# The second block of a decoder on one core: gate projection with moving tokens, alternating compressed tiles, conv taps moved, token turns spread, last gate block stored in halves

## What was changed

1. **Gate tile.** The weights become the stationary side and the tokens move: 24 matmuls of 512 columns in place of 96 of 24. The sigmoid is taken on 24x512 into `SGB`, PE turns it back with four transposes (`pe_turn_gates`) and ACT copies it to `GT`.
2. **Compressed tiles.** The two key groups, on the lower and the upper 64 partitions and in two banks, alternate from one matmul to the next.
3. **Taps.** 11 taps move from proj2 to NSA, where 23 run in place of 12, 13 in chunk 0 and 10 in chunk 1. In proj2 no tap stands any more between the gate tile's split and the first rotation; four stand behind the second compressed tile's, five behind the last split, ahead of NSA.
4. **Steps in NSA.** The turn, the query and the layer norm's parts move to later steps: the mean from (1, 13) to (2, 0), the square from (2, 13) to (2, 15).
5. **Token move.** Six of the eight chunks of `X` are turned and copied within heads 1, 6 and 7; the copies to `XH` stand between the last early products' copies.
6. **Start of the gates.** PE waits no longer for `x_home`; ACT waits for it ahead of the first write to `AE2`, behind half of the first block.
7. **Last gate block.** It is stored in two halves of 2 MB, the first behind half of its groups; the split of the first expert weights is divided around the last copy. `GM` is fetched with two DMAs a step: five pieces of 256 bytes and two of 128 bytes for each partition.

```diff
@@ pe_gate_tile, pe_turn_gates, pe_proj2
-    WH = c.WH[tile.p][:, :DC * 24].rearrange("p (k c) -> p k c", k=DC)
-    WL = c.WL[tile.p][:, :DC * 24].rearrange("p (k c) -> p k c", k=DC)
+    for k in range(DC):
+        own = slice(k * 24, k * 24 + P)
+        last = mm3(c, c.PB[:, tile.b, :], c.WH[tile.p][:, own], c.WL[tile.p][:, own], c.XH[:, k, :], c.XL[:, k, :],
+                   k == 0, k == DC - 1)
+    last.then_inc(c.sem("tile_done"), 1)
+def pe_turn_gates(c, pe, tile):
+    pe.wait_ge(c.sem("sigmoids"), 5)
     for tb in range(QB):
-        for k in range(DC):
-            last = mm3(c, c.PB[:, tile.b, tb * 24:tb * 24 + 24], c.XH[:, k, tb * P:tb * P + P],
-                       c.XL[:, k, tb * P:tb * P + P], WH[:, k, :], WL[:, k, :], k == 0, k == DC - 1)
-    last.then_inc(c.sem("tile_done"), 1)
...
-            for g in range(2):
-                rows = slice(g * HD, g * HD + HD)
-                for r in range(16):
-                    win = slice(half * 16 + r, half * 16 + r + 16 * (N_WIN - 1) + 1, 16)
-                    last = mm3(c, c.PB[:N_WIN, b + g, :P], c.KCH[rows, kv, win], c.KCL[rows, kv, win],
-                               WH[rows, r, :], WL[rows, r, :], half == 0 and r == 0, half == 1 and r == 15)
+            for r in range(16):
+                win = slice(half * 16 + r, half * 16 + r + 16 * (N_WIN - 1) + 1, 16)
+                for n, (K, W) in enumerate(((c.KCH, WH), (c.KCL, WH), (c.KCH, WL))):
+                    for g in range(2):
+                        rows = slice(g * HD, g * HD + HD)
+                        last = c.nc.tensor.matmul(c.PB[:N_WIN, b + g, :P], K[rows, kv, win], W[rows, r, :],
+                                                  start=(half, r, n) == (0, 0, 0), stop=(half, r, n) == (1, 15, 2))
             last.then_inc(c.sem("tile_done"), 1)
             cur.t += 1
             if (kv, half) == (0, 0):
                 rotate(1)
+                pe_turn_gates(c, pe, gate)
@@ act_proj2
-        A.activation(c.GT[:, :, :], c.PB[:, tile.b, :QB * 24].rearrange("p (t c) -> p t c", t=QB), ACT.Sigmoid)\
-            .then_inc(c.sem("ps_done"), 1)
+        A.activation(c.SGB[:24, 0, :], c.PB[:24, tile.b, :], ACT.Sigmoid).then_inc(c.sem("sigmoids"), 1)
+        gate = tile
     for kv in range(2):
         for half in range(2):
             tile = Tile(cur, 0, 0, 1)
             act_next(c, act, tile)
             cur.t += 1
+            if (kv, half) == (0, 0):
+                act.wait_ge(c.sem("proj2_turned"), 1)
+                A.activation(c.GT[:, :, :], c.PB[:, gate.b + 1, :QB * 24].rearrange("p (t c) -> p t c", t=QB), ACT.Copy)\
+                    .then_inc(c.sem("ps_done"), 1)
@@ dve_proj2
-    for _ in range(2):
-        dve_next(c, dve, one_tile(cur))
-        some()
+    dve_next(c, dve, one_tile(cur))
+    some()
+    dve_next(c, dve, one_tile(cur))
     dve_next(c, dve, one_tile(cur))
     rope(0)
-    some()
     for k in range(4):
         tile = Tile(cur, 0, 0, 1)
         dve_next(c, dve, tile)
...
             dve_query_terms(c, dve, 0, 6)
             dve.drain()
             dve_query_sum(c, dve, 0)
-        if k < 2:
-            some()
+        if k in (0, 3):
+            some(4 if k == 0 else 5)
@@ pe_nsa, dve_nsa
-        if ch > 0 and j == 4:
+        if ch > 0 and j == TURN_AT[ch]:
             pe.wait_ge(c.sem("bank3_read"), BANK3[f"turn{ch - 1}"])
             pe_turn_out(c, pe, ch - 1)
-        if ch < LAST_CHUNK and j == 8:
+        if ch < LAST_CHUNK and j == QUERY_AT[ch]:
             pe.wait_ge(c.sem("bank3_read"), BANK3[f"query{ch + 1}"])
             pe_turn_query(c, ch + 1, 3)
-        if (ch, j) == (1, 13):
+        if (ch, j) == (2, 0):
             pe.wait_ge(c.sem("bank3_read"), BANK3["mean"])
             pe.wait_ge(c.sem("ln_in"), 1)
             for k in range(CC):
                 last = c.nc.tensor.matmul(c.PB[:, 3, :], c.ONES[:, :], c.YC[:, k, :], start=k == 0, stop=k == CC - 1)
             last.then_inc(c.sem("ln_sum"), 1)
-        if (ch, j) == (2, 13):
+        if (ch, j) == (2, 15):
...
+TURN_AT = {1: 4, 2: 7, 3: 4}
+QUERY_AT = {0: 8, 1: 8, 2: 11}
...
-        if taps and j in TAP_STEPS:
+        if taps and j in TAP_STEPS[ch]:
             dve_conv_tap(c, dve, *taps.pop(0))
-        if (ch, j) == (1, 12):
+        if (ch, j) == (1, 16):
             assert not taps
             dve.drain().then_inc(c.sem("ln_in"), 1)
-        if (ch, j) in ((1, 15), (1, 16), (1, 17), (2, 0)):
-            k = (ch * CHUNK + j) - (CHUNK + 15)
+        if ch == 2 and 2 <= j < 2 + CC:
+            k = j - 2
...
-TAP_STEPS = (1, 4, 5, 6, 8, 13, 14, 15, 16, 17)
+TAP_STEPS = ((0, 1, 2, 4, 5, 6, 7, 8, 13, 14, 15, 16, 17), (1, 3, 4, 5, 6, 8, 13, 14, 15, 16), (), ())
@@ pe_choose, pe_turn_chunk, pe_turn_tokens
+        turns = turns_of(tile)
+        if turns:
+            pe.wait_ge(c.sem("early_kept"), tile.k * 2 + 2)
+        for n in turns:
+            pe_turn_chunk(c, pe, n, 6 + n % 2)
...
+TURN_HEADS = {1: (0, 1), PH - 2: (2, 3), PH - 1: (4, 5)}
+TURNED_EARLY = 2 * len(TURN_HEADS)
+def turns_of(head):
+    return TURN_HEADS.get(head.k, ()) if isinstance(head.k, int) else ()
+def pe_turn_chunk(c, pe, k, bank):
+    for tb in range(QB):
+        last = c.nc.tensor.transpose(c.PB[:, bank, tb * P:tb * P + P], c.X[:, k, tb * P:tb * P + P], c.IDENT[:, :])
+    last.then_inc(c.sem("tokens_turned"), 1)
...
-    for k in range(DC):
+    for k in range(TURNED_EARLY, DC):
         pe.wait_ge(c.sem("turn_copied"), k + 3)
-        for tb in range(QB):
-            last = c.nc.tensor.transpose(c.PB[:, 6 + k % 2, tb * P:tb * P + P], c.X[:, k, tb * P:tb * P + P],
-                                         c.IDENT[:, :])
-        last.then_inc(c.sem("tokens_turned"), 1)
+        pe_turn_chunk(c, pe, k, 6 + k % 2)
@@ act_choose
+        for n in turns_of(tile):
+            act_turn_chunk(c, act, n, n + 1, 6 + n % 2)
...
+    def chase(k):
+        act.wait_ge(c.sem("nx_ready"), (LAYERS + 1) * DC + (k + 1))
+        c.nc.scalar.activation(c.XH[:, k, :], c.NORM_PEER.SQ[:, k, :], ACT.Copy).then_inc(c.sem("nx_hi"), 1)
     for m in range(2 * PH, 2 * PH + 4):
         act_early(c, act, m, m % 2)
+        chase(m - 2 * PH)
     act.wait_ge(c.sem("best_centred"), 1)
     c.nc.scalar.activation(c.RGT[:, :, :], c.RGT[:, :, :], ACT.Exp).then_inc(c.sem("best_exp"), 1)
     for m in range(2 * PH + 4, N_CHOOSE):
         act_early(c, act, m, m % 2)
-    act_chase(c, act, LAYERS + 1, c.NORM_PEER, lambda k: None)
@@ pe_gates, act_gates
-    pe.wait_ge(c.sem("x_moved"), 16)
...
+            if last and q == PER_BLOCK - 1:
+                act.wait_ge(c.sem("gm_stored0"), BLOCKS // 2 * 16 + 16)
+                act_split(c, act, T_PEER, HEAD_P, L_EXPERTS // 2, (0,))
             act.wait_ge(c.sem("gm_full"), (i * 2 + s) * PER_BLOCK + (q + 3))
-            hot(q % 2, (i * 2 + s) * PER_BLOCK + (q + 2))
-            c.nc.scalar.activation(c.STG[s][:, :, q * 4:q * 4 + 4], tokens_inside(c, q % 2), ACT.Copy)\
-                .then_inc(c.sem("gm_copied"), 1)
-            half = q // DC
+            if not (last and q >= PER_BLOCK - 2):
+                hot(q % 2, (i * 2 + s) * PER_BLOCK + (q + 2))
+            home = halves[:, half, :, q % DC * 4:q % DC * 4 + 4] if last else c.STG[s][:, :, q * 4:q * 4 + 4]
+            c.nc.scalar.activation(home, tokens_inside(c, q % 2), ACT.Copy).then_inc(c.sem("gm_copied"), 1)
+            if last and q % DC == DC - 1:
+                act.drain()
+                act.dma_start(last_halves(gm)[half], halves[:, half, :, :]).then_inc(c.sem("gm_stored1"), 16)
+            if s == 0 and q == DC - 1:
+                act.wait_ge(c.sem("x_moved"), 16)
...
-    act.wait_ge(c.sem("x_moved"), 16)
...
-        block(BLOCKS // 2 - 1, s, N_GATES - (BLOCKS - 2 + s) * 2)
-    act.wait_ge(c.sem("gm_stored0"), BLOCKS // 2 * 16 + 16)
-    act_split(c, act, T_PEER, HEAD_P, L_EXPERTS // 2)
+        block(BLOCKS // 2 - 1, s, N_GATES - (BLOCKS - 2 + s) * 2, s == 1)
+    act_split(c, act, T_PEER, HEAD_P, L_EXPERTS // 2, (1,))
@@ pool_expert_loads
-        pool.wait_ge(c.sem(f"gm_stored{s}"), BLOCKS // 2 * 16 + 16)
+        pool.wait_ge(c.sem(f"gm_stored{s}"), BLOCKS // 2 * 16 + 16 + s * 16)
     pool.dma_start(c.GROW[:, :, :], gain).then_inc(c.sem("peer_tables_loaded"), 16)
     experts = [e for tile in PLAN for e in tile]
     for e, expert in enumerate(experts):
         s = e % 2
         if e >= 2:
             pool.wait_ge(c.sem("wg_ready"), e - 1)
-        pool.dma_start(c.GM[s][:, :].rearrange("p (b t) -> p b t", b=BLOCKS),
-                       gm[:, :, expert:expert + 1, :].rearrange("b p e t -> p b (e t)")).then_inc(c.sem(f"gm_loaded{s}"), 16)
+        whole = (BLOCKS - 1) * TOK_BLOCK
+        pool.dma_start(c.GM[s][:, :whole].rearrange("p (b t) -> p b t", b=BLOCKS - 1),
+                       gm[:BLOCKS - 1, :, expert:expert + 1, :].rearrange("b p e t -> p b (e t)"))\
+            .then_inc(c.sem(f"gm_loaded{s}"), 16)
```

(55 more changed lines are left out.)

26 lines of the change are left out of this document (17 added, 9 removed).

## The program it belongs to

```
hn = rmsnorm(h, mix_norm_g)
conv_a, conv_b, q, k_c, v_c, k_s, v_s, k_w, v_w, gate_logits = split(hn @ w_in)
y_conv = silu(layernorm(depthwise_conv_31_taps(conv_a * sigmoid(conv_b))))
g = sigmoid(gate_logits)              # 8 heads x 3
kc, vc = compress(k_c), compress(v_c) # 31 blocks of 32 tokens, two key groups
y_nsa = g0 * attend(q, kc, vc) + g1 * attend(rope(q), chosen k_s, v_s) + g2 * attend(rope(q), window k_w, v_w)
h = h + concat(y_conv, y_nsa) @ w_out
h = h + memory_attention(rmsnorm(h), rmsnorm(mem))
hn = rmsnorm(h, peer_norm_g)
s = (hn @ w_q as 8 heads x 2 halves of 128) . sub_keys     # 8 heads x 2 x 128 scores a token
16 best of each half, 16 best of the 256 sums; expert = first key * 128 + second key
y = sum over the 8 x 16 picks of softmax(best) * gelu(hn . u[expert]) * v[expert]
return rmsnorm(h + y, final_norm_g)
```

## Baseline

| | us |
|---|---|
| median of 3 runs (4580.11, 4587.26, 4588.24) | 4587.26 |
| the profiled execution | 4584.11 |
| its span in the trace | 4582.0 |
| proj2 to | 2803.5 |
| NSA to | 2979 |
| output and memory attention to | 3215 |
| choose, token move to | 3464 |
| gates to | 3622 |
| experts and the end to | 4582 |

### Its profile

One profiled execution on the slowest core, in us unless ns is written; L12 is line 12 of the kernel. 1 busy time (PEld: TensorE's weight loads), 2 busy tenths in 40 slices (PEclk: granted clock), 3 DMA queues, 4 the chain that ended last, 5 costly groups with the idle time before them and its releaser, 6 DMA issues.

```text
span 4582.0 us, 61847 instructions
## 1 busy us (share of the span) xinstructions
PE 4456.5 (97%) x22065; PEld 3737.2 (82%) x22065; DVE 2739.5 (60%) x4451; ACT 1736.2 (38%) x2856; POOL 612.5 (13%) x639
## 2 busy tenths in 40 slices
...
DMA packets 86661, 605.11 MB, mean 132 GB/s; under 512 B 10752, under 2 KB 11136, under 8 KB 19904
## 3 DMA queue, kind: packets, MB, share of 16 engines
...
...
## 4 chain that ended last, share of the span: by engine, by line
PE 88%; DVE 4%; ACT 2%; issue 2%; DVEq 2%; DMA 1%; POOLq 0%; ACTq 0%; POOL 0%; SPq 0%
PE PB L194 25%; PE PB L196 24%; PE PB L195 24%; PE PB L2671 3%; PE PB L1002 3%; PE PB L1217 2%; PE PB L2922 2%; PE PB L992 1%; PE PB L2938 1%; ACT WH L3078 1%; PE PB L2186 1%; PE PB L1230 1%; DVE WL L3128 0%; DVE YG L3115 0%; DVE WL L175 0%
## 5 line engine op out<-in xcount | busy, mean ns | idle before, releaser
L194 PE MATMUL PB<-XH,WH 128*128 128x512 f32 (+1 forms) x3280 | 1256.5, 383 | 31.8 <-DVE XL L245 17.9
L196 PE MATMUL PB<-XH,WL 128*128 128x512 f32 (+1 forms) x3280 | 1239.1, 378 | 0.0
L195 PE MATMUL PB<-XL,WH 128*128 128x512 f32 (+1 forms) x3280 | 1238.3, 378 | 0.0
L175 DVE TENSOR_TENSOR WL<-RAW,WH 128x1024 fp32r<-128x1024 f32 x520 | 634.7, 1262 | 494.0 <-ACT WH L167 472.3
L194 PEld LDWEIGHTS PB<-XH,WH 128*128 128x128 f32 x3280 | 617.8, 188 | 140.4 <-DVE XL L245 17.9
L167 ACT ACTIVATE WH<-RAW 128x1024 fp32r<-128x1024 f32 x506 | 506.4, 1049 | 513.6 <-PE PB L196 490.4
L196 PEld LDWEIGHTS PB<-XH,WL 128*128 128x128 f32 x3280 | 617.1, 188 | 100.2
L195 PEld LDWEIGHTS PB<-XL,WH 128*128 128x128 f32 x3280 | 618.1, 188 | 98.8 <-issue 1.7
L255 POOL TENSOR_TENSOR SQ<-SQ 128x512 f32<-128x512 f32 x49 | 71.3, 1455 | 2572.5 <-ACT SQ L237 2563.8
L3128 DVE TENSOR_TENSOR WL<-RAW,WH 128x1024 fp32r<-128x1024 f32 x220 | 269.7, 1226 | 221.8 <-ACT WH L3078 221.7
L194 PE MATMUL PB<-WH,WGH 128*128 128x512 f32 x768 | 301.6, 393 | 13.8 <-DVE WGL L3144 13.8
...
## 6 DMA issues: line engine op xcount, KB each, us to landing
...
gate_matrix<-STG ACTq DMA_DIRECT2D x6, 4096.0 KB, 12.3
GM<-gate_matrix POOLq DMA_DIRECT2D x128, 192.0 KB, 4.4
...
UV<-rows,IDX POOLq DMA_INDIRECT x128, 6.2
AE<-x_home SPq DMA_DIRECT2D x1, 2048.0 KB, 13.3
```

What stands on the lines that cost most here:

```text
L175: c.nc.vector.tensor_tensor(c.WL[p][:, cols], c.RAW[p][:, cols], c.WH[p][:, cols].bitcast(F32), ALU.subtract).then_inc(c.sem("w_split"), 1)
L194: c.nc.tensor.matmul(out, wh, xh, start=start, stop=False)
L195: c.nc.tensor.matmul(out, wh, xl, start=False, stop=False)
L196: return c.nc.tensor.matmul(out, wl, xh, start=False, stop=stop)
```

## Forecast, written ahead of the run

PE bounds most stages, but DVE ends proj2, copies and a store end choose, a store ends the gates. Terms -16.5 + 12 - 13 - 5.5 = -23 from 4584.1 give 4561 us, range 4544 to 4575.

## Timing with the edit

The kernel now needs 0.85% less time.

The changed kernel takes 4544.93 us (median of 4 runs, 4542.69 to 4545.69), the kernel before 4583.68 in the same comparison (4 runs): 0.9915 of its time, 95% interval 0.9897 to 0.9932, 38.8 us less. That is 0.9 us above the low end of the predicted range; the forecast of 4561 was 16 us too slow. The profiled execution took 4542.69, with a span of 4540.6, 41.4 under the span before.

| stage, by its marks | before | after | change | forecast |
|---|---|---|---|---|
| start to the first conv half on DVE | 2663.45 | 2662.06 | -1.4 | 0 |
| from there to `BC`, the start of NSA | 142.1 | 125.6 | -16.4 | -16.5 |
| NSA, four chunks | 173.5 | 173.3 | -0.2 | +12 |
| output, memory, to the first `QP` | 243.2 | 244.0 | +0.8 | 0 |
| heads, to the last early copy | 226.4 | 226.4 | 0.0 | 0 |

A forecast was written before the change was run, and what follows sets the result against it.

The forecast's parts named there:

- -16.5: End of proj2: 11 fewer taps on DVE, 1.47 us each, let NSA start at 2789 instead of 2805.5 us.
- +12: NSA: the eleven taps moved there cost 1.1 us each, 12 us in all.
- The gate tile as cover: Proj2: PE gains 12.3 us on the gate tile, none reaching NSA itself; it lets DVE run ahead.
- The zero for the alternating groups: Compressed tiles in proj2: alternating key groups gain 0, as a 5.2 us tile ends before DVE asks for it.
- the zero for part 4: NSA: moving turn, query and layer norm steps changes 0, with a microsecond or two either way.
- the first rival: NSA and experts' start: taps cost 4 us instead of 12, gates' end gains 10; 4549 us, chance 0.24.
- taps nearly free, clock held: NSA taps fall into DVE idle time, costing 4 us; clock holds at experts' start, -10; 4549 us, chance 0.24.
- The rival of late compressed tiles: Proj2: groups don't overlap, clock stays at half, query 4 us late; 4565 us, chance 0.06.
- -9.4: End of choose: seven fewer XH copies and six fewer chunks bring the gates' first instruction 9.4 us earlier.
- -5.5: End of the gates: halving the last store brings the first expert product to 3639.3 from 3644.78, 5.5 us earlier.
- Second GM DMA: Experts: smaller GM pieces add 0.15 us DMA a step, within 1.14 us of room; 0 change in time.
- the slower rival: Experts become DMA-bound if 128-byte pieces cost much more than 256-byte ones; 4594 us at 1.4 us a step, chance 0.03.

## Afterwards

### Why the prediction was right or wrong

**Proj2: right, by its steps.** 16.4 measured for 16.5 in this pair of profiles; the old proj2 took 142.1 and 146.5 us in two profiles, the new one 125.6 to 126.7 in the six whose edits don't touch it. The gate tile as cover is shown by the run with the old one, 12.1 us. The prediction's cover is PE alone; ACT, held in its order by the same tile, is part of it. The zero for the alternating groups was a little low: undone, they cost 2.9 us on the path. By the Trainium skill, TensorEngine Tiling (Array Packing), Theoretical Speedup, the gain could be up to twofold; the trace agrees with 1.85.

**NSA: the term that was mis-sized is "+12"**, eleven taps at 1.1 us, read from chunk 0's 51.2 against chunk 2's 38.7; NSA changed by -0.2. Three things were wrong in it, worth some 5, 4 and 3 us, which together make up the difference of 12.

The first is the price of a tap. The run with 12 taps puts the other eleven at some 7 us, against the mean of the eight profiles named below (7.6 against the changed kernel's own); the run without taps puts a tap at 0.78, eleven at 8.6. The reading took a difference between two chunks of one execution for the price of its taps. In two other executions of the same instructions chunk 0 took 46.40 and 45.97 us, so about 5 of the 12.5 us belong to that execution, in which PE's clock was lower (0.77, against 0.91 and 0.85). With the chunk without taps at 40.29, ten taps are 5.9 us, 0.59 each; the other 1.6 are the chunk's own. The ten taps of chunk 1 cost about 1.0 each, by chunks 1 and 2 together, so 1.1 was near for the eight that came there and too high for the three that came into chunk 0.

The second is the base. The old NSA took 173.53, 169.13 and 166.02 us in three profiles, 169.6 in the mean: the profile that the forecast stood on was 4 us above that mean. The new one took 168.4 to 175.2 in eight (the changed kernel's and those of six runs that undo other parts or cut `GM`, and the one with two taps moved in proj2), 172.6 in the mean. So NSA pays, about 3 us by the means, which these ranges don't separate from nothing. The third is the zero for part 4: the moved steps seem to give back some 3 us, by one profile with 12 taps against three of before. With the run that undoes them, parts 1 to 4 give 17.2 us where the sum had 4.5.

That the time still fell into the range, by 0.9 us, is owed to the room left for the first rival, not to the forecast's terms.

**The rival "taps nearly free, clock held" came nearest**, 4549, with 4 us for the taps and -10 at the end of the gates. Its reason is half right: the taps aren't free, 0.5 to 1.0 each. Part of what they cost may be PE's clock: chunk 1 is at 1.00 without taps, 0.81 to 0.97 with ten in eight profiles, 0.79 with twelve. No run separates the clock from the taps, and in chunk 0 the clock is 0.91 both without taps and in one profile with ten. The rival of late compressed tiles needed a clock that stays at half: it is 1.00 from 2756 to 2766, 0.78 and 0.88 in the next two stretches of 5 us, and the query waits for nothing.

**Heads, token move, gates: right.** 0 in the heads, -9.1 to the gates' first instruction for -9.4 and -12.1 to PE's first group; the further 2.1 us, from PE's first group to the last, aren't shown to be a gain, since that stretch takes 147.0 to 152.1 in the profiles, whatever was changed.

**End of the gates: mechanism right, size low.** POOL's wait fell to 7.81, the time of half the old store, not to the 9 taken for it with the weights beside; -8.0 in place of -5.5, and -6.5 against the run with the whole block. The clock held through the start of the experts, as the first rival had it; with the 1.9 us that the experts took less, the two stages make -9.9, near its -10, but no run shows that the 1.9 are the clock's. Parts 5 to 7 together were put at 18.5 and gave 21.0, with 18.5 inside its interval.

**Second GM DMA: right.** Experts 935.3 to 936.2 us in all profiles of the changed experts, 936.1 with one DMA a step, DMA share 0.82 in 800 us, and even all of it in small pieces leaves the time. So the slower rival was far off its point. By the Trainium skill, DMA: Bandwidth & Descriptors, Specifications, pieces under 512 bytes fall short of the line rate; the runs don't show a further loss between 256 and 128 bytes.
